# The last expert pass of a first layer scattered one stream after the other, a second layer that begins with query tiles, and one more expert chunk per layer held ahead

### What is the reference?

```python
for l in range(DEPTH):                      # second stack, DEPTH = 2
    last = l == DEPTH - 1
    hc = modulate(rmsnorm(xc, g_mix[l]), shc1, scc1)
    pc = hc @ (w_in[l][:, :KV_END] if last else w_in[l])
    ctx_kv = kv_heads(pc[..., :KV_END], kg_a[l], kg_b[l], None)
    h = modulate(rmsnorm(x, g_mix[l]), sh1, sc1)
    p = h @ w_in[l]
    x = x + gt1 * latent_mixer(p, ctx_kv, ...)
    h2 = modulate(rmsnorm(x, g_ffn[l]), sh2, sc2)
    x = x + gt2 * expert_choice_ffn(h2, ...)     # 16 experts, 32 tokens each
    if not last:
        xc = xc + gtc1 * context_mixer(...)
        xc = xc + gtc2 * expert_choice_ffn(hc2, ...)
```

### Which lines change?

In the last pass of layer one the scatter runs over the eight tiles of stream 0 and then those of stream 1, with the squares of stream 0 summed in between, and each stream has its own sum and its own norm. Layer two begins with the query tiles 0 and 1, which need stream 0 alone, and the order of the head norms follows. The chunk gu 3 (the fourth of an expert pass's first expert) is held in each layer; the gathered tokens of layer two lie closer together, the squares of layer one's second norm have two buffers instead of four, and the working area grows by 512 columns.

```diff
+def norm_order(layer):
+    return [2, 3, 0, 1, *range(4, 10)] if layer else list(range(10))
+def nth(layer, i):
+    return norm_order(layer).index(i)
...
-    out = [("kk", 0), ("kk", 1), ("ss", 0), ("vv", 0), ("ss", 1), ("vv", 1), ("swap", 0)] if layer else \
-        [("vv", 1), ("kk", 0), ("kk", 1), ("ss", 0), ("vv", 0), ("ss", 1), ("swap", 0)]
-    out += [ ("qa", 0), ("swap", 1),
-           ("ss", 2), ("qa", 1), ("ss", 3), ("swap", 2), ("qa", 2), ("swap", 3), ("ss", 4)]
+    if layer:
+        out = [("qa", 0), ("qa", 1), ("kk", 0), ("ss", 2), ("ss", 3), ("kk", 1), ("ss", 0), ("vv", 0), ("ss", 1), ("swap", 0),
+               ("vv", 1), ("swap", 1), ("swap", 2), ("qa", 2), ("swap", 3), ("ss", 4)]
+    else:
+        out = [("vv", 1), ("kk", 0), ("kk", 1), ("ss", 0), ("vv", 0), ("ss", 1), ("swap", 0), ("qa", 0), ("swap", 1),
+               ("ss", 2), ("qa", 1), ("ss", 3), ("swap", 2), ("qa", 2), ("swap", 3), ("ss", 4)]
...
-        out = [("ss1", 0)] + dense_jobs(layer) + branch_jobs("b", phase)
+        out = [("ss1", 0)] + [("ssx", 0)] * layer + dense_jobs(layer) + branch_jobs("b", phase)
...
-        out += [("eh", GROUP - 1), ("ey", GROUP - 1)] + (each("xs", KT) if g < GROUPS - 1 else []) + each("scat", KT)
+        out += [("eh", GROUP - 1), ("ey", GROUP - 1)] + (each("xs", KT) if g < GROUPS - 1 else [])
+        out += each("scat", 2 * KT if phase == "e03" else KT)
...
-HELD = {"e00": [("gu", 6), ("gu", 7)], "e10": [("gu", 6), ("gu", 7), ("dn", 0), ("dn", 1)]}
+HELD = {"e00": [("gu", 3), ("gu", 6), ("gu", 7)], "e10": [("gu", 3), ("gu", 6), ("gu", 7), ("dn", 0), ("dn", 1)]}
...
-        WORK = 15384
+        WORK = 15896
...
-        few = area(11264, 4, 512)
+        few = {0: area(12824, 2, 512), 1: area(12824, 4, T)}
...
+        lgc = dsum = area(13848, 512)
+        narrow = area(7704, KT, P)
+        def slots_in(layer, d):
+            return narrow[:, d] if layer else xs[:, d]
...
+            ("e00", ("gu", 3)): [area(9752, 1536), area(11288, 1536), area(14360, 512), area(15384, 512)],
...
+            ("e10", ("gu", 3)): [area(8728, 2560), area(11288, 1536)],
...
             pool.wait_ge(*R.evac("out", 0))
+            hold("e00", ("gu", 3), (1, 2, 3))
             hold("e00", ("gu", 7), (0, 1, 4))
             pool.wait_ge(*R.full("out", KT - 1))
+            hold("e00", ("gu", 3), (0,))
...
+            hold("e10", ("gu", 3), (1,))
             pool.wait_ge(*R.full("out", KT - 1))
+            hold("e10", ("gu", 3), (0,))
...
-                if layer:
-                    sumsq("ss1", 2 * T)
-                else:
+                if layer == 0:
...
-                        from_h("kk", i, kv, 2 * i, 2 * T, (2 if layer else 1) if i == 0 else 0)
+                        from_h("kk", i, kv, 2 * i, 2 * T, 1 if i == 0 else 0)
...
+                        from_h(job, i, c, i, nt, 1 if layer and job == "qa" and i == 0 else 0)
...
+                if last and layer == 0:
+                    def scatter(s, t):
+                        product("scat", KT * s + t, [(R.bank("scat", KT * s + t)[:, 0:T], [(ye[:, s, t * P:(t + 1) * P], og[:, s])])])
+                    def squares_of(s, tiles):
+                        R.phase("d1")
+                        job = ("ss1", "ssx")[s]
+                        for t in tiles:
+                            if t == 0:
+                                pe.wait_ge(*R.free(job))
+                            pe.wait_ge(*tile_squared.take())
+                            mm(R.bank(job)[:, 0:T], ones, h[:, t, s * T:(s + 1) * T], t == 0, t == KT - 1, R.filled(job) if t == KT - 1 else None)
+                        R.phase("e03")
+                    for t in range(KT):
+                        scatter(0, t)
+                    for t in range(KT):
+                        scatter(1, t)
+                        if 3 <= t < 7:
+                            squares_of(0, range(2 * t - 6, 2 * t - 4))
+                    squares_of(1, range(KT))
...
-                norm_root("ss1", rs2[:, 0, 0:w], sq2[:, 1, 0:w])
-                shifts(0, (0, 1) if layer else (0,))
+                norm_root("ss1", rs2[:, 0, 0:T], sq2[:, 1, 0:T])
+                shifts(0, (0,))
+                if layer:
+                    norm_root("ssx", rs2[:, 1, 0:T], sq2[:, 2, 0:T])
+                    shifts(0, (1,))
...
+                        if layer and (job, i) == ("qa", 2):
+                            move_key(1)
...
-                    squares("scat", 2 * T, tile_squared)
+                    for s in range(2):
+                        for t in range(KT):
+                            act.wait_ge(*R.evac("scat", KT * s + t))
+                            A(h[:, t, s * T:(s + 1) * T], X[:, t, s * T:(s + 1) * T], ACT.Square).then_inc(*tile_squared.inc())
...
-                norm("ss1", ms2[:, 0, 0:w], rs2[:, 0, 0:w], sq2[:, 1, 0:w], (0, 1) if layer else (0,))
+                norm("ss1", ms2[:, 0, 0:T], rs2[:, 0, 0:T], sq2[:, 1, 0:T], (0,))
+                if layer:
+                    norm("ssx", ms2[:, 1, 0:T], rs2[:, 1, 0:T], sq2[:, 2, 0:T], (1,))
...
+                if last and layer == 0:
+                    for s in range(2):
+                        c = slice(s * T, (s + 1) * T)
+                        for t in range(KT):
+                            dve.wait_ge(*R.full("scat", KT * s + t))
+                            STT(X[:, t, c], R.bank("scat", KT * s + t)[:, 0:T], mod[:, 40 + t, s:s + 1], X[:, t, c], ALU.mult, ALU.add)\
+                                .then_inc(*R.freed("scat", KT * s + t))
+                    dve.wait_ge(*R.evac("scat", 2 * KT - 1))
+                else:
+                    residual("scat", 40, nt // T)
```

More of the change, by code:

```diff
@@ L473, in slots_of @@
         def slots_of(a, s):
-            return a.rearrange("p (e r) -> p e r", r=64)[:, :, 32 * s:32 * s + 32]
+            r = a.shape[1] // GROUP
+            return a.rearrange("p (e r) -> p e r", r=r)[:, :, 32 * s:32 * s + 32]
         def q1(L, name, j=0, w=1):
@@ L555, in two_stacks @@
         eachrow = area(12824, 32, CAP)
-        lgc = area(13848, 512)
+        lgc = dsum = area(13848, 512)
+        narrow = area(7704, KT, P)
+        def slots_in(layer, d):
+            return narrow[:, d] if layer else xs[:, d]
         flat = crow.rearrange("p a b -> p (a b)")
@@ L985, in dense @@
                             pe.wait_ge(*R.loaded(c))
-                        from_h(job, i, c, i, nt)
+                        from_h(job, i, c, i, nt, 1 if layer and job == "qa" and i == 0 else 0)
                         if i == 3:
@@ L992, in dense @@
                         w = 2 * T if i < 2 else nt
-                        product("ss", i, [(R.bank("ss", i)[:, 0:w], [(block64, sq2[:, i % 4, 0:w])])])
+                        product("ss", i, [(R.bank("ss", i)[:, 0:w], [(block64, sq2[:, nth(layer, i) % 4, 0:w])])])
                     elif job == "swap":
@@ L1067, in dense @@
                 pe.wait_ge(*sum_ready.take())
-                product("ss2", 0, [(R.bank("ss2")[:, i:i + 1], [(qsum[:, i * P:(i + 1) * P], ones[:, 0:1])]) for i in range(nt // P)])
+                product("ss2", 0, [(R.bank("ss2")[:, i:i + 1], [(dsum[:, i * P:(i + 1) * P], ones[:, 0:1])]) for i in range(nt // P)])
                 logits(KT - 2)
@@ L1157, in gate_up @@
                                 for n in range(parts_n):
-                                    mm(R.bank(job, e)[rows_n * n:rows_n * n + rows_n, 0:wide_n], xs[:, k, 64 * e:64 * e + rows_n],
+                                    mm(R.bank(job, e)[rows_n * n:rows_n * n + rows_n, 0:wide_n], slots_in(layer, k)[:, rows_n * e:rows_n * e + rows_n],
                                        part_of(blocks, 4 * kk + 2 * w, n, parts_n), k == 0, k == 7,
@@ L1214, in experts @@
                 pe.wait_ge(*picked_ready.take())
-                for t in range(KT):
-                    product("scat", t, [(R.bank("scat", t)[:, s * T:(s + 1) * T], [(ye[:, s, t * P:(t + 1) * P], og[:, s])])
-                                        for s in range(nt // T)])
+                if last and layer == 0:
[19 more added lines that the diff above has]
+                    for t in range(KT):
+                        product("scat", t, [(R.bank("scat", t)[:, s * T:(s + 1) * T], [(ye[:, s, t * P:(t + 1) * P], og[:, s])])
+                                            for s in range(nt // T)])
                 if not last:
@@ L1267, in squares, with squares_few @@
                     A(h[:, t, 0:nt], X[:, t, 0:nt], ACT.Square).then_inc(*signal.inc())
-            def squares_few(nt, tiles):
+            def squares_few(layer, nt, tiles):
+                room = few[layer].shape[1]
                 for t in tiles:
                     act.wait_ge(*R.evac("out", t))
-                    if t == 4 or t > 5:
+                    if t == room or t > room + 1:
                         act.wait_ge(*square_added.take())
-                    A(few[:, t % 4, 0:nt], X[:, t, 0:nt], ACT.Square).then_inc(*sq_ready.inc())
```

(52 more changed lines are left out.)

### Where does the old version spend its time?

The page is one execution under the profiler, slowest core; times in us unless marked ns, Lnnn a source line. Parts: engine busy times, 40 slices in busy tenths (PEclk is TensorE's granted clock), DMA queues, the critical chain, the costliest instruction groups (busy, mean ns, idle before and its releaser), DMA issues.

```text
span 2788.2 us, 31223 instructions
## 1 busy us (share of the span) xinstructions
PE 2500.2 (90%) x12790; PEld 1616.5 (58%) x12790; DVE 987.2 (35%) x2140; ACT 548.5 (20%) x1241; POOL 15.6 (1%) x29
## 2 busy tenths in 40 slices
PE   7999999999999999999998998988899998656565
PEld 5688888778888654444444342342377886323232
DVE  6723541541762245454643120220255343101010
ACT  2412111421211254310001111111344001000000
POOL 0000000000000000000000000000000000000000
PEclk9999999999999999999999999999999999878788
DMA  9625554625664300133434999999722649999997
GB/s 394 240 103 230 228 235 181 241 91 203 236 247 181 121 31 31 61 151 151 181 130 172 391 428 428 428 427 428 329 76 91 257 182 386 427 428 428 427 427 331
DMA packets 53751, 708.04 MB, mean 254 GB/s; under 512 B 5793, under 2 KB 7841, under 8 KB 10865
## 3 DMA queue, kind: packets, MB, share of 16 engines
q1 hardware_dynamic: 50194, 690.80, 60.4%
q0 software_dynamic: 3424, 15.32, 1.5%
HBM read 705.05 MB, written 1.05 MB: 253 GB/s over the span
## 4 chain that ended last, share of the span: by engine, by line
PE 71%; DMA 22%; DVE 4%; ACT 3%; issue 1%; SPq 0%; DVEq 0%; ACTq 0%
PE bank L703 70%; DMA ring<-weights 21%; PE bank L702 1%; DMA X<-x_cols 1%; DVE work L1607 0%; DVE work L1608 0%; ACT work L1298 0%; ACT work L1297 0%; ACT work L1299 0%; DVE work L1712 0%; ACT work L1459 0%; DVE work L1713 0%; ACT work L1425 0%; ACT work L1518 0%; DVE small L1861 0%
## 5 line engine op out<-in xcount | busy, mean ns | idle before, releaser
L703 PE MATMUL bank<-h,ring 128*128 128x256 f32 (+1 forms) x3744 | 993.9, 425 | 14.3 <-ACT h L1305 13.9
L703 PEld LDWEIGHTS bank<-h,ring 128*128 128x128 f32 x3744 | 711.0, 191 | 283.5 <-issue 195.3
L703 PE MATMUL bank<-ring,work 128*32 128x256 f32 (+1 forms) x4448 | 572.0, 517 | 209.7 <-DMA ring<-weights 205.0
L703 PEld LDWEIGHTS bank<-ring,work 128*32 128x32 f32 (+1 forms) x4448 | 215.0, 133 | 543.3 <-issue 319.5
L703 PE MATMUL bank<-work,ring 128*128 128x256 f32 (+2 forms) x1824 | 476.6, 418 | 2.7 <-ACT work L1378 1.3
L703 PEld LDWEIGHTS bank<-work,ring 128*128 128x128 f32 x1824 | 345.6, 190 | 116.4 <-issue 77.7
L703 PE MATMUL bank<-work 128*128 128x128 f32 (+4 forms) x1256 | 218.0, 387 | 24.0 <-ACT work L1451 5.3
L1582 DVE SCALAR_TENSOR_TENSOR ring<-ring,crow 128x1024 f32<-128x1024 f32 x192 | 229.3, 1221 | 20.3 <-DMA ring<-weights 19.5
L2046 DVE TENSOR_TENSOR work<-bank,work 128x512 f32<-128x512 f32 (+1 forms) x32 | 17.9, 558 | 598.0 <-ACT work L1508 598.0
L703 PEld LDWEIGHTS bank<-work 128*128 128x128 f32 (+3 forms) x1256 | 145.6, 181 | 86.8 <-issue 37.1
L1635 DVE SCALAR_TENSOR_TENSOR X<-bank,mod,X 128x256 f32<-128x256 f32 x152 | 68.2, 481 | 251.4 <-PE bank L703 250.6
(11 more groups left out here) (203 smaller groups left out, 1310.9 us busy)
## 6 DMA issues: line engine op xcount, KB each, us to landing
ring<-weights SPq DMA_DIRECT2D x324, 2048.0 KB, 20.2
ring<-weights SPq DMA_DIRECT2D x8, 1024.0 KB, 12.5
h<-held POOLq DMA_DIRECT2D x1, 2048.0 KB, 7.9
h<-held POOLq DMA_DIRECT2D x2, 1024.0 KB, 8.5
cst<-held POOLq DMA_DIRECT2D x2, 768.0 KB, 18.0
X<-x_cols SPq DMA_DIRECT2D x1, 1024.0 KB, 16.1
X<-x_cols POOLq DMA_DIRECT2D x1, 1024.0 KB, 18.4
crow<-held POOLq DMA_DIRECT2D x2, 512.0 KB, 8.7
```

The costliest lines, as they stand in the source:

```text
L703: nc.tensor.matmul(o, l, r, start=start, stop=stop)
```

### How fast was the old version?

| | us |
|---|---|
| median of 3 runs | 2796.75 |
| lowest, highest | 2793.66, 2799.86 |
| profiled execution | 2789.96 (span 2788.2) |
| TensorE busy (share of the span) | 2500.2 (90%) |
| VectorE, ScalarE busy | 987.2, 548.5 |
| chain that ended last | TensorE 71%, DMA 22%, VectorE 4%, ScalarE 3% |
| mean granted TensorE clock | 0.961 |

### What was predicted before the run?

The border was taken as bound by a TensorE, ScalarE and VectorE chain, the expert stretches by chunks arriving at 426 GB/s. Gains of 6.5 + 0 + 4.5 = 11 us from 2796.75 gave 2785.75; expected 2785.5 us, within 2779 to 2792.

### Faster or slower?

Change in run time: -0.49%.

| | before | after |
|---|---|---|
| median, us | 2794.92 | 2781.26 |
| lowest to highest, us | 2791.11 to 2799.86 | 2779.82 to 2786.39 |
| ratio of after to before | | 0.9951, 95% interval 0.9939 to 0.9962 |
| profiled execution, us | 2789.96 | 2786.39 |

The changed kernel is 13.7 us faster by the medians (2794.92 - 2781.26). The two profiled executions are only 3.6 us apart, because the one of after came 10 us late to the experts of layer one (its first gathers there stand at 1533.19 us, before at 1523.20). Of that, 8.6 us arose in the first stack, which the change doesn't touch: one and the same wait, at the start of the second stack, stands at 931.03 us before and at 939.61 after. So the stretches are compared, each from its own start.

A forecast was written before the change was run, and what follows sets the result against it.

The forecast's parts named there:

- The border's step: Between the layers: the 5.18 us idle nearly vanishes and 1.3 us of gating with it, a gain of 6 to 7 us.
- The idle time: At the border, TensorE's 5.18 us before the first scaled tile should nearly vanish, stream 0's root running under stream 1's sums.
- The other 1.3 us: Layer two's key products, said gated by the shifts, take 15.38 us against 14.06; gone once key tiles come two query tiles later.
- Layer one's chunk: Layer one's expert pass: a third held chunk leaves five refills and a longer pause; gain about 0.
- The forecast's reason: Layer one's experts: the ring's six slots were full again, and the next slot is freed when it was before.
- Layer two's chunk: Layer two's experts: the extra chunk lands in 3.9 us of idle DMA time, one chunk fewer remains; gain 4 to 4.9 us.
- What the forecast feared: Head norms' new order opens waits before layer two's first scores, extra load delays the ring: 10 us lost, 2806 us; slower 0.03.

### Why the total came out near the forecast, though the border was sized too small

The kernel went from 2794.92 to 2781.26 us, ratio 0.9951 (0.9939 to 0.9962). The forecast was 2785.5 us, within 2779 to 2792, as a gain of 11 us: 6.5 at the border between the layers, none from the chunk held ahead in layer one and 4.5 from the one in layer two. It came near because the two chunks were sized about right and what was missing at the border, 2.7 to 3.6 us, was less than the range's width.

**The main cause.** Layer two begins with work that needs one stream only. Before, TensorE summed the squares of both streams, then idled 5.18 us while ScalarE and VectorE made the root, the scaled h and its shift for both, and then ran at a lowered clock for a while (0.62 of full speed in the 4 us around the end of the wait). Now stream 0 has its own sum and norm, which run while TensorE sums stream 1, and the query tiles need only stream 0. The stretch from the start of layer one's last scatter to the first gate product behind layer two's attention went from 183.99 to 173.87 us. With the border put back, and both chunks held, the kernel took 2792.89 us and this stretch 183.07 us: 9.2 us more in the stretch, 11.6 by the medians. With the border alone changed and no extra chunk held it took 2788.97 us, and the stretch 173.92 us.

**The border's step was mis-sized: 6.5 us forecast, 9.2 to 10.1 measured.** The idle time was read rightly (the 5.18 us in front of layer two's first product became 1.12). The other 1.3 us were put down to ScalarE's shifts of h, said to hold back layer two's first product (the key tiles), which took 15.38 us where 14.06 were due. That step was wrong: it was the clock. With the border put back, the granted clock was 0.50 (1.2 GHz of 2.4) in the window behind the wait; with the border put back and the wait filled with useless matmuls it stayed at 1.00, and the key product took 13.90 us, not 15.97, while the sixteen shifts took their 6.5 us as before. A second fall was not foreseen at all: before, a wait of 2.02 us shortly ahead of the first transposes of the attention's probabilities was followed by

```profile
2055.43 1.11 PE L703 MATMUL bank<-work,cst 128*128 128x256 f32 x2 [2.02 <-ACT work L1425]
2056.33 1.91 PE L702 MATMUL bank<-cst,work 128*128 128x128 f32 x8
2058.17 1.51 PE L703 MATMUL bank<-work 64*128 64x512 f32 x4
```

and in the changed kernel, behind 1.76 us, by

```profile
2056.78 0.70 PE L728 MATMUL bank<-work,cst 128*128 128x256 f32 x2 [1.76 <-ACT work L1474]
2057.32 1.04 PE L727 MATMUL bank<-cst,work 128*128 128x128 f32 x8
2058.29 1.13 PE L728 MATMUL bank<-work 64*128 64x512 f32 x4
```

(timelines of TensorE: start, busy, instructions, idle before): the eight transposes and four score matmuls in the last two rows take 2.17 us (1.04 + 1.13) where they took 3.42 (1.91 + 1.51). The 9.2 us by pieces, against the kernel with the border put back: 4.0 us up to the first product (19.23 to 15.20), 3.3 from there to the first attention scores (46.39 to 43.12), and 1.9 from there on. The kernel with the filled wait, which holds the clock but not the order, has 2.1 of the 3.3 (44.32) and 1.6 of the 1.9, and loses 0.8 us in front of the first product: 2.9 us in all. So about 3.7 us of the border's gain go with the clock, where the forecast had 1.3 under another name. Each piece is read from one execution, and the second fall in part from chance: behind waits of 2.02 us at this place the clock fell in three kernels of four, and behind 1.76 to 1.77 us in none of four.

On this, the Trainium skill, "TensorE: Matmul & The Clock Gate", section "What's actually happening", has TensorE's clock at 1.2 GHz when the engine has been idle and at 2.4 GHz when it has been busy. The traces agree: 0.50 in the windows behind the waits of 5.19 us (border put back) and 7.22 us (key tiles first, all else kept), 1.00 in the work that runs without a break. The Trainium skill, in the same section, also says that the number of slow matmuls at a kernel's start differs between its runs. The traces here show the like in the middle of the work, in one execution of each kernel: behind equal waits of 2.02 us the four score matmuls took 1.51, 2.08 and 2.08 us in three kernels with key tiles first, and 1.13 in the one with the filled wait.

**What of the border does it.** Not the scatter by stream: with the scatter tile by tile again, and separate sums, norms and query tiles first kept, the kernel took 2779.68 us (ratio 0.9943, 0.9926 to 0.9960), and the wait in front of layer two's first product was 0.16 us. The order is needed: with key tiles first and all else kept it took 2794.85 us, behind a wait of 7.22 us, since the key tiles need stream 1, whose norm now comes second. Separate norms and scatters without an order that uses them are 2.6 us worse in the stretch than the joint ones (185.70 against 183.07). Whether query tiles first would gain as much with one joint norm was not measured.

**Layer one's chunk: forecast 0, measured 0.** Without it, and layer two's kept, the kernel took 2781.35 us, at the same ratio of 0.9951, and layer one's experts took 459.0, 461.8 and 462.1 us in three kernels without it against 458.9 and 461.7 to 461.9 in five with it (two sizes, set by the clock in front of and behind them). The forecast's reason fits too. The weights are streamed through a ring of six slots; the chunks that the expert pass consumes before its held ones set how many refills can start, and the slots were full again before the held chunks had been used. One more held chunk means one refill less (12.8 MB against 14.7 in the same 44 us) and a longer pause of the DMA engines (5.0 us idle against 2.4 in 16 us); their share is back at 0.96 to 1.00 in both some 48 to 49 us behind VectorE's last step in front of the experts.

**Layer two's chunk: forecast 4 to 4.9 us, measured 4.9 in the mean.** From the first gathers of layer two's experts to the end, the six kernels that hold it took 445.9, 447.2, 443.1, 444.1, 442.9 and 442.1 us (mean 444.2), the two that don't 449.2 and 449.0 (mean 449.1). The pair of profiles alone gave 3.3. The whole times are no sharper: 3.1 us by the ratio with the border put back (both chunks against none, 0.3 to 5.6), 7.6 by the medians with the border changed (2788.97 us without any extra chunk, 2781.35 with layer two's). The DMA engines' idle time at the start of these passes was filled. Windows of 4 us, before:

```profile
2340.00:2344.00 4.00, 4.00 (x42) 3.36 (x44) 1.64 (x4) 0.00 (x0) 0.00 (x0) 0.71 0.09 37
2344.00:2348.00 4.00, 4.00 (x57) 2.55 (x46) 0.82 (x2) 0.00 (x0) 0.00 (x0) 1.00 0.53 131
```

and after:

```profile
2340.00:2344.00 4.00, 4.00 (x45) 2.95 (x44) 1.63 (x4) 0.00 (x0) 0.00 (x0) 0.78 1.02 428
2344.00:2348.00 4.00, 4.00 (x52) 2.86 (x48) 1.13 (x3) 0.00 (x0) 0.00 (x0) 1.00 0.84 272
```

Idle time of 3.6 and 1.9 us (4 us times 1 less 0.09 and 0.53) became 0 and 0.6: 4.9 us less, which is one chunk.

**What the forecast feared did not come.** The new order of the head norms opened no wait in front of the first scores (before, 0.69 us of waits stood there, after none), and the extra load delayed nothing that can be seen: from the gates to layer two's experts it is 174.22 us before and after.

### What carries over to other kernels?

Where an engine waits for a norm or another chain of small steps over several independent parts, give each part its own chain and begin the next stage with work that needs only the first part; splitting the chains without changing that order gained nothing here (2794.85 us, and 2792.89 with the chains joined). Price a wait of TensorE with what follows it: read the granted clock in windows behind each wait before giving slow matmuls another cause. A load moved ahead is worth its transfer time only if the transfers are without a break afterwards: look for the next place where the ring stands full, since there it is given back.

### What did the runs show of the hardware beyond expectation?

Short waits of TensorE were followed by the half clock in some executions and not in others, each kernel being profiled once. Behind a wait of 2.48 us in front of the last scatter the kernel before stood at 0.57 in the window and took 8.69 us for 32 instructions; the three other kernels with the same scatter took 7.17 behind the same wait, while all three had lost 1.7 us behind a wait of 2.52 us just ahead (8.78 us for 32 expert instructions against 7.09). In the first stack, whose code is the same in all, a wait of 2.08 us was followed by 48 matmuls in 11.4 us at the full clock in the kernel before, and by the same 48 in 16.1 us, in part at 0.50, in the changed one: 4.7 of the 10 us by which that execution came late. So a single pair of profiles can differ by 1.5 to 5 us at such a place without any change in its code. The eight profiled executions ended the stages ahead of layer one's experts up to 10 us apart (1521.8 to 1531.8 us at VectorE's last step there).
